# One core, hybrid attention, recurrence and expert block: half of the input projection moved between the expert steps

## The chip, the cores and the metric

The kernel runs on one core of one Trainium2 chip. The metric is the device time of one execution in microseconds (us), the median of several runs. TensorE is called PE below, VectorE DVE, ScalarE ACT, GpSimd POOL and SyncE SP. DMAs are issued by SP, ACT and POOL, each in the order of its own program.

## What is computed

One decoder block on 512 tokens of width 1024, float32 throughout. Tiles are 128 tokens, so there are four.

```
h = rms_norm(x, norm_mix_g)
p = h @ w_in                               # 1024 -> queries, keys, values, gates, recurrence inputs
y_nsa  = nsa_mixer(...)                    # 8 heads x 64, three branches: compressed, selected, window
y_rwkv = rwkv7_mixer(...)                  # 8 heads x 64, a recurrence over the tokens
x = x + concat(y_nsa, y_rwkv) @ w_out
x = x + peer_ffn(rms_norm(x, norm_ffn_g))  # 8 heads x 16 experts of 16384, a row of u and a row of v each
out = rms_norm(x, norm_final_g)
```

In the recurrence every token's input is mixed with the one before it (`p + (prev - p) * mu`), and the state runs from token to token. Attention of a tile needs keys and values of that tile and of those ahead of it; the compressed keys are made from blocks over all 512 tokens. The experts of a token depend on its own row after the mixer.

## The kernel before

**Projection.** `project` (from line 110) is a block of its own. It loads the four tiles of x, scales and turns them into `hT` (1024 x 512), and then works through 22 chunks of 128 columns of `w_in`, in the order of the list `ORDER`: for each chunk a load of 512 KB into a ring of two, 8 matmuls of 512 tokens (line 403), and a copy out of PSUM by ACT (lines 357 to 361). The profile counts two records for each such float32 matmul. For the 14 chunks of the recurrence DVE mixes neighbouring tokens (lines 317 and 319) and SP stores the result to the DRAM tensor `mixed_rows`; the query chunks go to `query_rows`. Between chunks PE also makes the compressed keys and values (lines 386, 393, 396), and at the end the token-major values and gates (line 409).

**Tile 0.** `flow` (from line 413) begins a second block. Its generators `attention(t)`, `recurrence(t)` and `mixed(t)` are the same on PE, ACT and DVE: each `yield` ends a stage, and a tile has 86 stages, which are 35 of attention, 40 of the recurrence and 11 of `mixed` (the product with `w_out`, the residual, the second norm and its transposes). SP first loads the tile's queries and mixed rows back (`tile_in`). For tile 0 all the stages run one after another (`first.all()`). Attention (lines 657 to 686 on PE) ends before the recurrence (lines 709 to 935) begins, and the scratch buffers of attention lie over those of the recurrence. `w_out` is loaded when the step "o" of the recurrence is done. Then the experts of heads 0 and 1 are chosen (queries at line 994, scores at 1002, DVE's top-k at 1579 to 1645).

**The expert loop.** There are 32 heads of tiles, n = 0 to 31, and 16 ticks for each n. In each tick POOL gathers a block of 128 rows of `peer_u` and one of `peer_v` (512 KB each, lines 618 and 629, rings of eight), DVE takes a dot product (line 1660), and every fourth tick PE adds four blocks of v rows with weights (line 1037). Between these, PE makes the queries of head n + 2 (line 994, weights from `in_wq_sk` by SP). `Ahead.until` puts the 86 stages of tiles 1, 2 and 3 between the ticks, by the table `AHEAD`: tile 1 over ticks 0 to 94, tile 2 over 96 to 220, tile 3 over 224 to 348. Every engine follows its own program in order, so a stage that waits holds up what stands behind it on its engine.

## Time and profile before

| | us |
|---|---|
| median of 3 runs (1902.93 to 1911.73) | 1908.53 |
| the profiled execution | 1904.25 |
| its span, first to last instruction | 1902.5 |
| mean granted clock of PE | 0.782 of full |
| PE busy / DVE busy / ACT busy / POOL busy, of the span | 68% / 60% / 25% / 52% |
| moved by DMA | 627.14 MB, 330 GB/s over the span |

The times of the sections below come from the profiled execution, whose span lies 1.75 us under its own time. "Share" of DMA is the mean busy share of the 16 DMA engines, and where many transfers overlap the profile shows it slightly over 1.

### The profile page before, as it was taken

The page shows a single profiled execution, that of the slowest core. Times are in us where ns is not written, and L with a number is a line of the kernel's source. Part 1 is how long each engine was busy: PE and PEld are TensorE (multiplying, and loading weights), DVE is VectorE, ACT ScalarE, POOL GpSimd, SP SyncE. Part 2 cuts the span into 40 slices and gives each one's busy share as a digit, 9 for nine tenths or more (in the row PEclk, how much of TensorE's full clock was granted, in tenths as well). Part 3 has the DMA queues.
Part 4 walks back from the last instruction along what each step waited for, and adds up shares of the span by engine and source line. Part 5 has one row for each costly group of instructions (what it writes and reads, how often), then busy time and mean ns, then how long its engine had stood idle before and what let it go on. Part 6 is the DMA issues. An engine that isn't in the chain of part 4 may idle for free.

```text
span 1902.5 us, 21191 instructions
## 1 busy us (share of the span) xinstructions
PE 1292.1 (68%) x6966; PEld 738.8 (39%) x6966; DVE 1138.1 (60%) x3128; ACT 483.4 (25%) x1516; POOL 987.7 (52%) x1075
## 2 busy tenths in 40 slices
PE   7999878668589758757876588578773344443333
PEld 4545467434366324435642244357531112221000
DVE  3022242387786568768667677687676666666641
ACT  1100541134421234342122254421221112111001
POOL 3000000145665566666665666666666666667763
PEclk9999578858799867778888788788777777667557
DMA  6343101489998999999999999999999999999996
GB/s 212 103 111 89 59 1 77 148 299 339 385 380 339 411 375 409 409 362 394 409 386 408 409 409 409 369 388 403 385 409 409 409 409 404 409 409 410 406 405 231
DMA packets 176652, 627.14 MB, mean 330 GB/s; under 512 B 19744, under 2 KB 28960, under 8 KB 175136
## 3 DMA queue, kind: packets, MB, share of 16 engines
q0 software_dynamic: 147456, 536.94, 72.0%
q1 hardware_dynamic: 27632, 84.97, 12.3%
q10 hardware_dynamic: 1456, 3.88, 0.6%
q8 instruction: 57, 0.93, 0.2%
q14 instruction: 51, 0.42, 0.1%
HBM read 616.80 MB, written 6.82 MB: 328 GB/s over the span
## 4 chain that ended last, share of the span: by engine, by line
DMA 21%; PE 19%; DVE 16%; POOL 12%; issue 7%; ACT 2%; POOLq 0%; ACTq 0%; DVEq 0%
DMA sb<-in_peer_v,sb 16%; DVE sb L1660 7%; PE ps L1037 7%; POOL sb L629 6%; POOL sb L618 6%; DMA sb<-in_peer_u,sb 4%; PE ps L994 3%; PE ps L749 2%; DVE sb L1423 1%; PE ps L657 1%; PE ps L686 1%; DVE sb L1428 1%; PE ps L741 1%; PE ps L882 1%; PE ps L881 1%
## 5 line engine op out<-in xcount | busy, mean ns | idle before, releaser
L618 POOL DMA_INDIRECT sb<-in_peer_u,sb x512 | 485.5, 948 | 543.5 <-DVE sb L1645 350.1
L1660 DVE CUSTOM_DVE_ANT_0 sb<-sb,ps 128x1024 f32<-128x1024 f32 x512 | 619.8, 1215 | 167.3 <-DMA sb<-in_peer_u,sb 165.6
L629 POOL DMA_INDIRECT sb<-in_peer_v,sb x512 | 486.5, 950 | 351.7 <-PE ps L1037 211.4
L1037 PE MATMUL ps<-sb 128*32 128x512 f32 x2048 | 355.3, 827 | 379.1 <-DMA sb<-in_peer_v,sb 378.9
L1037 PEld LDWEIGHTS ps<-sb 128*32 128x32 f32 x2048 | 73.3, 135 | 564.7 <-issue 561.7
L994 PE MATMUL ps<-sb 128*128 128x128 f32 x1024 | 154.4, 318 | 23.0 <-ACT sb L1307 21.9
L994 PEld LDWEIGHTS ps<-sb 128*128 128x128 f32 x1024 | 147.0, 230 | 31.5 <-issue 31.2
L403 PE MATMUL ps<-sb 128*128 128x512 f32 x352 | 152.1, 592 | 0.8 <-DVE sb L271 0.8
L749 PE MATMUL ps<-sb 128*128 128x128 f32 (+1 forms) x960 | 129.3, 295 | 4.1 <-DVE sb L1428 2.4
L749 PEld LDWEIGHTS ps<-sb 128*128 128x128 f32 x960 | 122.3, 208 | 17.0 <-issue 7.5
L1315 ACT ACTIVATE sb<-sb 128x32 f32<-128x32 f32 x512 | 112.5, 307 | 1.0
L657 PE MATMUL ps<-sb 64*128 64x32 f32 (+4 forms) x192 | 83.7, 525 | 30.1 <-DVE sb L1393 25.7
L403 PEld LDWEIGHTS ps<-sb 128*128 128x128 f32 x352 | 66.3, 189 | 84.6 <-issue 83.4
L1393 DVE CUSTOM_DVE_ANT_0 sb<-ps,sb 128x32 f32<-128x32 f32 (+4 forms) x96 | 37.1, 386 | 94.5 <-PE ps L657 63.0
L1130 ACT COPY sb<-ps 128x512 f32<-128x512 f32 x76 | 44.3, 586 | 193.2 <-PE ps L749 70.3
L1423 DVE TENSOR_TENSOR sb<-ps,sb 128x512 f32<-128x512 f32 x56 | 36.6, 685 | 62.6 <-PE ps L749 35.2
L959 PE MATMUL ps<-sb 128*128 128x512 f32 x128 | 67.3, 671 | 6.8 <-DMA sb<-in_w_out 6.0
L1109 ACT COPY sb<-ps 32x128 f32<-32x128 f32 (+4 forms) x96 | 35.2, 367 | 115.7 <-PE ps L669 90.5
L657 PEld LDWEIGHTS ps<-sb 64*128 64x128 f32 x192 | 37.9, 245 | 67.8 <-DVE sb L1393 38.4
L686 PE MATMUL ps<-sb 128*64 128x128 f32 x320 | 60.6, 331 | 0.0
L1295 ACT ACTIVATE sb<-sb 128x16 f32<-128x16 f32 x32 | 9.9, 309 | 196.5 <-DVE sb L1624 196.5
L317 DVE TENSOR_TENSOR sb<-sb 128x512 f32<-128x512 f32 x14 | 9.7, 692 | 82.8 <-ACT sb L361 82.8
(242 smaller groups left out, 1580.6 us busy)
## 6 DMA issues: line engine op xcount, KB each, us to landing
sb<-in_wq_sk SPq DMA_DIRECT2D x64, 576.0 KB, 9.3
sb<-in_w_out SPq DMA_DIRECT2D x8, 2048.0 KB, 12.1
sb<-in_w_ch SPq DMA_DIRECT2D x22, 512.0 KB, 4.0
sb<-in_peer_u,sb POOLq DMA_INDIRECT x512, 9.1
sb<-in_peer_v,sb POOLq DMA_INDIRECT x512, 8.9
sb<-in_x SPq DMA_DIRECT2D x8, 512.0 KB, 6.6
mixed_rows<-sb SPq DMA_DIRECT2D x14, 256.0 KB, 4.4
sb<-mixed_rows SPq DMA_DIRECT2D x4, 896.0 KB, 7.2
```

The source lines that it names most:

```text
L403: mm = pe.matmul(ps[:, i % 2, :], ring[:, i % 2, c, :], hT[:, c, :], start=(c == 0), stop=(c == DC - 1))
L618: pool.indirect_dma_start(u_ring[:, s, :], None, K.peer_u, bass.IndirectOffsetOnAxis(ap=idx[:, n % 4, j:j + 1], axis=0)).then_inc(u_in[s], 16)
L629: pool.indirect_dma_start(v_ring[:, s, :], None, K.peer_v, bass.IndirectOffsetOnAxis(ap=idxT[:, n % 4, g:g + 1], axis=0)).then_inc(v_in[s] ...
L657: pe.matmul(ps[:, B5, 0:width(t, br)], q_t[half, pair, :], keys_, start=True, stop=True).then_inc(score_out, 1)
L686: mm = pe.matmul(dst, K.tok[:, b, at:at + HD], probT[:, j % 2, b * P:(b + 1) * P], start=False, stop=(br == 2 and b == t))
L749: mm = pe.matmul(ps[:, BANK[f"{name}{g}"], c * n:(c + 1) * n], lhs[:, c, :], r_[:, c, :], start=True, stop=True)
L959: mm = pe.matmul(ps[:, B5 + half, :], yT[:, c, :], w_out[:, c, half * 512:(half + 1) * 512], start=(c == 0), stop=(c == DC - 1))
L994: mm = pe.matmul(ps[:, 4, s * P:(s + 1) * P], wq[:, s, c, :], h2T[:, c, :], start=(c == 0), stop=(c == DC - 1))
L1037: mm = pe.matmul(ps[32 * j:32 * j + 32, half, :], block[:, n % 2, 4 * j + q, :], v_ring[:, p % RING, half * 512:(half + 1) * 512], start=F ...
L1315: b = f(block[:, n % 2, g, :], place[:, g % 4, :], ACT.Copy, scale=wT[:, g:g + 1])
L1423: Dr.done(tt(dst[g], bank(BANK[f"{name}{g}"]), over(mask, 4), mul), f"{by or name}{g}")
L1660: ttr(out=u_ring[:, s, :], in0=u_ring[:, s, :], in1=flat(ps[:, 2:4, :]), scale=1.0, scalar=0.0, op0=mul, op1=add, accum_out=z[:, n % 2, j: ...
```

## The change

**Buffers and blocks.** `project` is gone as a block of its own, and its steps stand in `flow` as one more generator. The projection's buffers, and a set of attention buffers for tile 0 (`near`), lie over the rings of u and v, and tile 0's attention uses PSUM banks 0, 1, 2, while the recurrence uses 5, 6, 7.

**Front.** The first two tiles of x are turned, then the chunks run. All 22 are loaded through a ring of three and multiplied for tokens 0 to 255 alone; only `CKC` and `CVC` (the inputs of the compressed keys and values) take all 512 tokens. The mixed rows of tile 0 stay in SBUF. The order of the chunks puts those of the recurrence first. After 16 chunks the function `opening` pairs each of the last 6 chunks and the 4 token-major tiles with a stage of the recurrence of tile 0, and then each of the 35 stages of attention with one of the 30 stages that the recurrence has left.

**Later.** The 20 chunks that are left for tokens 256 to 511 are loaded again, on ACT's queue, into a ring of two, and multiplied between the ticks (`project_later`), two stages for each, one stage every third tick from tick 4 on. The second stage of each stores its result (queries, mixed rows) or copies it into the keys.

**Others.** In the recurrence the products AkT, RbT and RkT come later in the order, for every tile. The experts of head 1 are chosen in ticks 0 and 1 and no longer ahead of the loop. The mixed rows of tile 2 are loaded when the loop is at n = 11.

```
+    ORDER = ([CR + 12, CR + 13, CR + 4, CR + 5, CKC, CVC, CR + 6, CR + 7] + [CR + c for c in (8, 9, 10, 11, 0, 1, 2, 3)]
+             + [CKS, CKW, CQ, CQ + 1, CQ + 2, CQ + 3])
+    FRONT = 16
...
+    def due_later(n, tick):
+
+        return min(max((16 * n + tick - 4) // 3 + 1, 0), 2 * len(LATER))
...
+    def opening(project, attention, recurrence, mixed):
+
+        for _ in range(FRONT):
+            next(project)
+        for _ in project:
+            next(recurrence)
+        for _ in attention:
+            next(recurrence, None)
+        for _ in recurrence:
+            pass
+        for _ in mixed:
+            pass
...
+                    for hT, at in ((hT_a, 0), (hT_b, HALF)) if chunk in (CKC, CVC) else ((hT_a, 0),):
+                        for c in range(DC):
+                            mm = pe.matmul(ps[:, b, at:at + HALF], ring[:, i % 3, c, :], hT[:, c, :],
+                                           start=(c == 0), stop=(c == DC - 1))
...
+            def project_later(ahead):
+                for j, chunk in enumerate(LATER):
+                    b = later_bank(ahead.run)
+                    pe.wait_ge(w2_ring_in[j % 2], 16 * (j // 2) + 16)
+                    free(b)
+                    for c in range(DC):
+                        mm = pe.matmul(ps[:, b, 0:HALF], ring2[:, j % 2, c, :], hT_b[:, c, :],
+                                       start=(c == 0), stop=(c == DC - 1))
+                    mm.then_inc(out2, 1)
+                    held[b] = kept2, j + 1
+                    yield
+                    yield
...
-            first = Ahead(before(0))
-            first.all()
...
+            opening(project(), attention(0), recurrence(0), mixed(0))
...
+                        act.wait_ge(mixed2, rw_later[chunk] + 1)
+                        act.dma_start(K.m_dram[2:4, :, c * P:(c + 1) * P].rearrange("t p n -> p t n"),
+                                      mx2.rearrange("p (t n) -> p t n", n=P)).then_inc(m2_stored, 16)
+                    if j + 2 < len(LATER):
+                        load_later(j + 2)
...
+                        dve.wait_ge(kept2, j + 1)
+                        if w:
+                            dve.wait_ge(m2_stored, 16 * w)
+                        tt(mx2, st2[:, 0:HALF], st2[:, 1:HALF + 1], ALU.subtract).then_inc(shifted2, 1)
```

How the order of the instructions changes on PE, at the three places that the prediction speaks of. First the end of the front, before: PE's rows where the attention of tile 0 ends and its recurrence begins (L657 is a score, L666 and L669 are transposes of probabilities, L682 and L686 products with the values; L716 to L749 belong to the recurrence).

```order
L682 MATMUL ps<-sb 64x128
L669 MATMUL ps<-sb 128x128
L686 MATMUL ps<-sb 64x128 x2
L716 MATMUL ps<-sb 128x128 x8
L723 MATMUL ps<-sb 8x128 x4
L731 MATMUL ps<-sb 128x128 x4
L709 MATMUL ps<-sb 128x128 x4
L773 MATMUL ps<-sb 128x512
L709 MATMUL ps<-sb 128x128 x8
L741 MATMUL ps<-sb 128x128 x24
```

In the changed kernel the first stages of the recurrence (L682, L689, L697, L675, L742) stand between the last chunks (L554, now of 256 tokens) and the token-major tiles (L585).

```order
L554 MATMUL ps<-sb 128x256 x32
L682 MATMUL ps<-sb 128x128 x8
L689 MATMUL ps<-sb 8x128 x4
L554 MATMUL ps<-sb 128x256 x8
L697 MATMUL ps<-sb 128x128 x4
L554 MATMUL ps<-sb 128x256 x8
L675 MATMUL ps<-sb 128x128 x4
L554 MATMUL ps<-sb 128x256 x16
L585 MATMUL ps<-sb 128x280 x8
L742 MATMUL ps<-sb 128x512
L585 MATMUL ps<-sb 128x280 x8
```

Then, further on in the changed kernel, a stage of attention (L623, L632, L635, L648, L652) alternates with one of the recurrence (L715, L675, L707). Before, both were separate stretches.

```order
L623 MATMUL ps<-sb 128x128
L635 MATMUL ps<-sb 128x128
L648 MATMUL ps<-sb 64x128
L675 MATMUL ps<-sb 128x128 x8
L623 MATMUL ps<-sb 128x128
L635 MATMUL ps<-sb 128x128
L652 MATMUL ps<-sb 64x128
L707 MATMUL ps<-sb 128x128 x8
L623 MATMUL ps<-sb 128x32
L632 MATMUL ps<-sb 32x128
```

The third place is the expert loop on PE in ticks 14 to 20 or so, with attention of tile 1 between (L983 and L989 are the two small products that turn indices and weights). Nothing of the projection stood here before; now a chunk of 8 matmuls (L597) stands between two stages.

```order
L648 MATMUL ps<-sb 64x128
L983 MATMUL ps<-sb 128x16
L597 MATMUL ps<-sb 128x256 x8
L623 MATMUL ps<-sb 128x256
L635 MATMUL ps<-sb 128x128 x2
L652 MATMUL ps<-sb 64x128 x2
L623 MATMUL ps<-sb 128x32
L632 MATMUL ps<-sb 32x128
L652 MATMUL ps<-sb 64x128 x2
L989 MATMUL ps<-sb 128x16
```

## Rows read from the trace of the kernel before

**Rows 1.** The page, 40 slices of 47.6 us: busy tenths, granted clock, DMA, GB/s.
```profile
PE   7999878668589758757876588578773344443333
...
PEclk9999578858799867778888788788777777667557
DMA  6343101489998999999999999999999999999996
GB/s 212 103 111 89 59 1 77 148 299 339 385 380 339 411 375 409 409 362 394 409 386 408 409 409 409 369 388 403 385 409 409 409 409 404 409 409 410 406 405 231
```
**Rows 2.** Windows of the front: stretch, its length, busy us of each engine, clock, DMA share, GB/s.
```profile
17.30:177.00 159.70, 159.67 (x424) 74.66 (x425) 29.15 (x52) 14.41 (x25) 1.75 (x4) 1.00 0.45 124
177.00:196.00 19.00, 14.97 (x64) 11.63 (x62) 4.81 (x16) 2.85 (x10) 0.00 (x0) 1.00 0.13 40
196.00:241.00 45.00, 40.01 (x120) 22.19 (x120) 11.38 (x80) 24.35 (x105) 0.00 (x0) 0.51 0.13 51
241.00:262.80 21.80, 11.49 (x46) 8.31 (x46) 10.17 (x19) 14.40 (x38) 0.00 (x0) 0.51 0.00 0
262.80:331.00 68.20, 60.59 (x499) 53.03 (x499) 23.14 (x36) 15.11 (x29) 0.00 (x0) 0.92 0.10 41
331.00:346.50 15.50, 15.38 (x32) 6.53 (x32) 1.40 (x3) 1.58 (x4) 0.00 (x0) 0.91 0.65 248
346.50:369.50 23.00, 8.47 (x44) 7.72 (x44) 10.95 (x40) 5.87 (x11) 0.00 (x0) 0.74 0.13 51
```
**Rows 3.** Timeline of PE: start, us, what, records, idle before and its end.
```profile
17.33 44.99 PE L403 MATMUL ps<-sb 128*128 128x512 f32 x104 [0.78 <-DVE sb L271]
...
65.60 7.25 PE L386 MATMUL ps<-sb 128*128 128x64 f32 x64
...
176.65 15.32 PE L409 MATMUL ps<-sb 128*128 128x280 f32 x64
196.09 0.41 PE L657 MATMUL ps<-sb 64*128 64x32 f32 x2 [4.11 <-DMA sb<-query_rows]
```
**Rows 4.** Windows, the middle of the attention of tile 0.
```profile
206.00:239.00 33.00, 32.51 (x98) 17.50 (x98) 8.53 (x59) 20.60 (x90) 0.00 (x0) 0.50 0.00 1
```
**Rows 5.** Timeline of POOL: gathers of u that begin n = 0, 8, 16, 24, and the last.
```profile
369.56 1.12 POOL L618 DMA_INDIRECT sb<-in_peer_u,sb  x1 [350.12 <-DVE sb L1645]
...
751.18 0.94 POOL L618 DMA_INDIRECT sb<-in_peer_u,sb  x1 [0.30 <-issue]
...
1129.04 0.93 POOL L618 DMA_INDIRECT sb<-in_peer_u,sb  x1 [0.30 <-issue]
...
1500.34 0.94 POOL L618 DMA_INDIRECT sb<-in_peer_u,sb  x1 [0.31 <-issue]
...
1848.29 0.93 POOL L618 DMA_INDIRECT sb<-in_peer_u,sb  x1 [0.30 <-DVE sb L1660]
```
**Rows 6.** Windows of the loop: n = 4, then n = 0 to 7, 8 to 15, 24 to 31.
```profile
551.00:603.00 52.00, 44.37 (x352) 34.43 (x344) 39.69 (x101) 9.72 (x32) 30.20 (x32) 0.93 0.90 344
...
369.00:751.00 382.00, 283.77 (x1630) 170.59 (x1630) 273.97 (x816) 127.46 (x416) 224.09 (x236) 0.79 0.94 363
751.00:1129.00 378.00, 272.37 (x1650) 159.56 (x1650) 271.42 (x758) 120.59 (x370) 243.80 (x256) 0.81 1.01 398
...
1500.00:1848.00 348.00, 146.86 (x762) 59.51 (x762) 219.82 (x565) 44.22 (x177) 239.54 (x255) 0.64 1.03 408
```
**Rows 7.** Timeline of POOL: the ninth gather of u.
```profile
388.76 0.94 POOL L618 DMA_INDIRECT sb<-in_peer_u,sb  x1 [9.38 <-DVE sb L1660]
```
**Rows 8.** DMA issues of the whole run: count, KB each, median us from issue to landing.
```profile
sb<-in_wq_sk SPq DMA_DIRECT2D x64, 576.0 KB, 9.3
...
sb<-in_w_ch SPq DMA_DIRECT2D x22, 512.0 KB, 4.0
...
mixed_rows<-sb SPq DMA_DIRECT2D x14, 256.0 KB, 4.4
```

More of the change, by code:

```diff
@@ new lines, in flow, with width @@
+    Fin_d = Steps(sem("final_dve_step"), ["eps", "rstd", "out"])
+    keys = Steps(sem("top_key_step"), [f"{n}{s}" for n in ("max", "idx", "cut", "max2", "idx2", "index") for s in range(2)])
+    R = Steps(sem("route_step"), ["cand", "best", "pos", "cut", "best2", "pos2", "row", "col", "hit",
+                                  "val", "sum", "idx", "by_row"])
+    G = Steps(sem("gelu_step"), ["sq", "poly", "arg", "sum_inv", "gate", "half", "wt", "by_row"])
+    def width(t, br):
+        return 32 if br == 0 else (t + 1) * P
@@ new lines, in opening, with __init__, until @@
+    def opening(project, attention, recurrence, mixed):
[9 more added lines that the diff above has]
+            pass
+    class Ahead:
+        def __init__(self, stages, due_):
+            self.stages, self.run, self.due = stages, 0, due_
+        def until(self, n, tick):
+            while self.run < self.due(n, tick):
+                next(self.stages)
+                self.run += 1
@@ L790, in recurrence @@
                 yield
-                pair("AkT", kT, aT)
-                for g in GR:
-                    read(f"AkT{g}", Dr)
-                yield
                 for g in GR:
@@ L822, in recurrence @@
                     read(f"X4T{g}", Ar)
-                yield
-                pair("RkT", kT, rT)
-                for g in GR:
-                    read(f"RkT{g}", Dr)
                 yield
@@ L851, in recurrence @@
                     turn(f"TT{g}", Tm[g])
+                yield
+                pair("AkT", kT, aT)
+                for g in GR:
+                    read(f"AkT{g}", Dr)
                 yield
@@ L894, in recurrence @@
                 yield
+                w("rT")
+                pair("RbT", bT, rT)
+                for g in GR:
+                    read(f"RbT{g}", Dr)
+                yield
                 for g in GR:
@@ L903, in recurrence @@
                     read(f"TT_2{g}", Ar)
+                yield
+                pair("RkT", kT, rT)
+                for g in GR:
+                    read(f"RkT{g}", Dr)
                 yield
@@ L1049, in _ @@
                 scores(n)
-                index_rows(n)
-            ahead = Ahead(tile for t in range(1, NT) for tile in before(t))
+            index_rows(0)
+            ahead = Ahead((stage for t in range(1, NT) for stage in before(t)), due)
+            later_half = Ahead(project_later(ahead), due_later)
             for n in range(N + 2):
                 for tick in range(16):
-                    if tick == 0 and 2 <= n + 1 < N:
+                    if tick == (0 if n else 2) and n + 1 < N:
                         index_rows(n + 1)
@@ L1517, in recurrence @@
                 yield
+                masked(RbT, "RbT", K.m_from)
+                yield
+                yield
+                masked(RkT, "RkT", K.m_from)
                 yield
@@ L1716, in _ @@
                         gelu(n - 1, tick)
-                    if tick == 1 and 2 <= n + 1 < N:
+                    if n == 0 and tick < 2:
+                        for part in range(5):
+                            (best_keys, route)[tick](1, part)
+                    if tick == (1 if n else 2) and n + 1 < N:
                         keep_rows(n + 1)
```

996 lines of the change are left out of this document (553 added, 443 removed), and 29 rows, old and new, of tables (Ar, Dr, Pr).

## The prediction

> **What bounds the kernel now.** I read the page's 40 slices first, to see where the DMA engines are full. They are nearly idle for the first eight slices, and from the ninth on they are busy nine tenths or more at up to 409 GB/s [rows 1]. So there are two regimes: a front of some 370 us in which no expert row is fetched, and a loop that moves memory. The POOL timeline gives the border. The first gather of u is issued at 369.56 us and the last at 1848.29 us, 1478.7 us for 512 steps, and the kernel ends 54 us later [rows 5]. The last eight heads, where nothing else runs, take 348 us at a DMA share of 1.03 and 408 GB/s: 2.72 us a step is what memory allows [rows 5, 6]. The heads of tiles 1 and 2 take 378 and 371 us, those of tile 0 take 381.6 us [rows 5].
>
> Then the windows of the front, cut at its stages, to see which engine sets each [rows 2]. PE is busy all of the 159.7 us of the chunks at full clock. After that it waits 4.1 us for the queries to come back from DRAM [rows 3]. The attention of tile 0 takes 45.0 us with PE busy 40.0 us at a clock of 0.51, the first stages of the recurrence 21.8 us with PE half idle, and the rest of it 68.2 us with PE busy 60.6 us at 0.92. The product with w_out takes 15.5 us, and norm, queries and choice of experts 23.0 us. In the front the bound is PE, or a chain of small steps through PE, ACT and DVE. In the loop it is DMA, with PE close behind in places: in n = 4 PE is busy 44.4 of 52 us at 0.93 while the DMA share falls to 0.90 [rows 6].
>
> A measurement of this kernel can tell about 0.5% (9.5 us) from no change.
>
> **The change part by part.** The sum is made against the profiled execution's own time, 1904.25 us; the median shown is 4.3 us above it, 0.2%.
>
> *The front, rebuilt from its stages.*
> - Start. The first chunk begins at 17.33 us [rows 3]. Now only two tiles of x are turned ahead of it, but the second lands behind two weight loads. I take 14.5 us; it lies between 12.5 and 18.
> - Chunks. 104 records of 512 tokens take 44.99 us, 0.433 us each, and a chunk has 16: 6.92 us [rows 3]. With 256 tokens a chunk should take half, 3.46 us, since the weight loads (74.7 us of 159.7) are hidden and stay so [rows 2]. 20 x 3.46 + 2 x 6.92 = 83.0 us.
> - The compressed part stays: 7.25 us for L386 [rows 3] and about 1 us behind it. The token-major tiles stay: 15.3 us [rows 3].
> - The turning of tiles 2 and 3 now stands between chunks, and goes back and forth between PE and DVE: 5 us.
> - The first ten stages of the recurrence now stand between chunks. Their chain of 21.8 us is hidden under 36 us of chunks and token-major tiles; what remains is PE's own work, 11.49 x 0.51 = 5.9 us at full clock [rows 2].
> - The 4.1 us for the queries go, and some 2 us take their place: attention waits for the gates' tanh.
>
> Side by side begins at 14.5 + 83.0 + 8.3 + 15.3 + 5 + 5.9 + 2 = 134.0 us.
> - Side by side. At full clock attention is 40.01 x 0.51 = 20.4 us of PE and the rest of the recurrence 60.59 x 0.92 = 55.7 us [rows 2], together 76.1 us. ACT's 24.4 + 15.1 and DVE's 11.4 + 23.1 us fit beneath. The clock is the open quantity. In 33 us of attention PE was busy 32.5 us and was still granted 0.50, that is 1.2 GHz [rows 4]; in the recurrence it got 0.92. With small attention matmuls a quarter of the work I take 0.85: 89.5 us, and 10 us for 30 changes between stages at a third of a us each. 99.5 us, where the parts took 45.0 + 68.2. Bounds: 86 us at full clock, 160 us at 0.51 all through.
>
> The Trainium skill ("TensorE: Matmul & The Clock Gate", on the clock gate) says that the throttled rate is the default and that sustained activity releases it. By that rule the stretch, which leaves PE no long pause, would run at full clock in 86 us, and the sum below would be 13.5 us lower. The trace does not agree in its attention stretch [rows 4].
> - w_out and the rest: 15.5 + 23.1 us as before, since w_out is asked for when the step "o" is done and some ten pairs of stages still follow. If that cover is missing it costs up to 8 us.
>
> First gather at 134.0 + 99.5 + 38.6 = 272.1 us, against 369.6: **97.5 us gained**, between 35 and 120.
>
> *The first steps.* Head 1's choice no longer stands ahead of the first dot product. Before, POOL stood 9.4 us at its ninth gather for that [rows 7]. The same DVE work now comes behind the first two dots: 2 us gained (0 to 5).
>
> *The loop, n = 0 to 7.* Added DMAs: 20 loads of 512 KB (10.5 MB); 14 stores of mixed rows and 4 of queries, 128 KB each (2.4 MB); 8 copies of 64 KB (0.5 MB). 13.4 MB at 409 GB/s are 33 us. They stand on ACT's queue, and SP's and POOL's queues keep theirs. A load is asked for nine ticks (over 20 us) ahead; loads of 576 KB in the loop land after 9.3 us [rows 8], so PE does not wait for it. The store is followed three ticks (8 us) later by DVE's wait for it, while stores took 4.4 us in an idle front [rows 8]: close, and behind that wait stand the dot products.
>
> Added on PE: 20 x 3.46 = 69 us at full clock, 87 us at 0.79. PE is busy 284 of 382 us there [rows 6], so 371 of some 420 us would be busy. In the head that is already bound by PE (n = 4) and its neighbours, a head gains 2.7 chunks = 9.2 us of PE against 4.4 us of DMA; the difference, 5 us in each of three heads, surfaces. In n = 0 and 1 the DMA engines have room for some 9 us. ACT gets 20 copies and issues (some 30 us beside 127 busy), DVE 28 operations (13 us beside 274): hidden, as both have over 100 us free [rows 6]. Sum: 33 + 15 - 9, about **40 us lost**. Bounds: 15 us, if the bytes fit into the share that is missing in n = 0 to 7 (0.94 of 1.03, 33 us), and 128 us, if each chunk takes 3.46/0.79 = 4.4 us and 2 us for its bank, and nothing hides.
>
> The skill ("DMA: Bandwidth & Descriptors", measured bandwidth) advises transfers of at least 1 MiB for three quarters of the peak; by that alone the added bytes would go at 60% and cost 55 us instead of 33. Here the 576 KB loads run inside a stream of 408 GB/s [rows 6, 8], so the trace does not bear it out.
>
> *The rest.* Tiles 1 to 3 do the same work. The later AkT, RbT and RkT shorten chains that only tile 0 feels: nothing, at most 3 us. The mixed rows of tile 2 are asked for some ticks ahead of their use at tick 146: nothing; if late, up to 10 us. n = 8 and later run as before.
>
> Sum: 1904.25 - 97.5 - 2 + 40 = 1844.75, say **1845 us**.
>
> **The rivals.**
> 1. *Full clock side by side* (the skill's rule, as a mechanism of this kernel: the recurrence's full-width matmuls stand within a few us of every attention stage and keep the clock up). For it: 0.92 to 1.00 wherever wide matmuls are dense [rows 2]. Against it: [rows 4]. 86 us instead of 99.5: 1831 us.
> 2. *They take turns.* Each stage waits for the copy that ACT or DVE makes behind the other stream's, and the stretch takes what both took, 113 us: 1858 us. Against it: both engines have half their time free.
> 3. *PE becomes the bound in n = 0 to 7.* Half of what a chunk takes on PE surfaces beyond the DMA's 33 us. For it: n = 4 [rows 6], and a chunk is one burst longer than a tick allows. 75 us lost instead of 40: 1880 us.
> 4. *Half clock side by side*, as in attention now: 160 us: 1905 us, no change.
> 5. *Slower: nothing of a later chunk hides.* Each holds bank 6 between two transposes of attention, PE waits for ACT's copy, DVE for the store, and both rings of gathers run dry. 128 us in n = 0 to 7: 1933 us. It decides from 5.0 us a chunk on, where 20 chunks eat the 99.5 us gained. Against it: 100 us of idle PE [rows 6].
>
> **How the numbers follow.** Chances: the forecast 0.59, rival 1 0.10, rival 2 0.06, rival 3 0.15, rival 4 0.06, rival 5 0.04. The forecast's own spread is 1820 to 1879 (front 85 to 107 us gained, loop 25 to 60 us lost). The range takes in rivals 1, 2 and 3 and leaves out 4 and 5 and the tails: 1815 to 1890. Faster by over 0.5%: 0.90; within 0.5%: 0.06; slower: 0.04.
>
> **What would show it.** The first gather of u near 272 us; the first attention score near 134; a half chunk of 16 records in 3.46 us; a clock near 0.85 side by side. In the loop, n = 0 to 7 near 420 us instead of 382 with a DMA share near 1, and n = 8 to 31 unchanged. The prediction is wrong if the first gather comes after 300 us, if heads 0 to 7 take over 450 us, or if PE or DVE wait long for later chunks, their loads or stores.

## The result, and the profile after

The changed kernel takes 1877.78 us (median of 4 runs, 1876.47 to 1882.73), the kernel before 1910.13 us beside it (4 runs, 1902.93 to 1916.44). The ratio is 0.9843 with a 95% interval of 0.9807 to 0.9878: faster by 30 us (37 to 23 by the interval), where 63 were forecast against the median. The profiled execution took 1877.90 us, the forecast for it was 1844.75. The time lies inside the range given and the sign is right. The gain is a little under half of the forecast, and the time is close to what rival 3 gave (1880 us).

First the page's 40 slices of the changed kernel, now 46.9 us each (busy tenths of PE, granted clock in tenths, DMA share in tenths, GB/s).

```profile
PE   6999867986888788658875787578754435444333
...
PEclk9999876797979878778888798788787766566667
DMA  5430338898879999999999999999999999999996
GB/s 207 135 115 1 132 108 291 297 398 323 324 265 378 393 366 354 410 384 384 379 414 409 409 408 409 371 380 381 413 409 409 409 409 390 409 409 409 409 408 235
```

Against [rows 1], the loop begins in the sixth slice instead of the eighth. But its first ten slices run at 265 to 398 GB/s. PE is busy eight tenths in most of them. The timeline of POOL says when the heads n = 0, 8, 16 and 24 begin, and when the last gather of u goes out:

```profile
271.63 1.12 POOL L501 DMA_INDIRECT sb<-in_peer_u,sb  x1 [252.22 <-DVE sb L1817]
...
718.00 0.93 POOL L501 DMA_INDIRECT sb<-in_peer_u,sb  x1 [0.30 <-issue]
...
1102.69 0.94 POOL L501 DMA_INDIRECT sb<-in_peer_u,sb  x1 [0.30 <-issue]
...
1473.82 0.94 POOL L501 DMA_INDIRECT sb<-in_peer_u,sb  x1 [0.30 <-issue]
...
1821.95 0.94 POOL L501 DMA_INDIRECT sb<-in_peer_u,sb  x1 [0.30 <-DVE sb L1832]
```

With [rows 5] this is the whole account. The front is 97.9 us shorter (271.63 against 369.56). Heads 0 to 7 are 64.8 us longer (446.4 against 381.6) and heads 8 to 15 are 6.8 us longer (384.7 against 377.9). Heads 16 to 31 and the 54 us at the end are the same within 0.2 us. -97.9 + 64.8 + 6.8 is -26.3 us, and the two profiled executions differ by 26.35.

**The front.** The timeline of PE in the changed kernel (start, us, records, idle before and what ended it). L554 is a chunk in front, L623 a score, L928 the product with w_out, L965 the queries' product with the keys of the experts.

```profile
16.38 9.36 PE L554 MATMUL ps<-sb 128*128 128x256 f32 x32 [0.88 <-DVE sb L1465]
...
38.39 32.86 PE L554 MATMUL ps<-sb 128*128 128x256 f32 x144 [0.78 <-DVE sb L1465]
...
139.96 0.26 PE L623 MATMUL ps<-sb 64*128 64x32 f32 x1 [0.21 <-DVE sb L1525]
...
231.63 16.10 PE L928 MATMUL ps<-sb 128*128 128x512 f32 x32 [0.87 <-ACT sb L1166]
...
267.23 6.75 PE L965 MATMUL ps<-sb 128*128 128x128 f32 x32 [5.29 <-DMA sb<-in_wq_sk]
```

A record of 256 tokens takes 32.86/144 = 0.228 us, so a chunk of 16 takes 3.65 us where 3.46 was forecast. Attention starts at 139.96 us, 6 us late. The last row is a new wait: PE stands 5.3 us for a load of the queries' weights.

The windows of the changed kernel (stretch, length, busy us of PE, PEld, DVE, ACT and POOL with their instructions, granted clock, DMA share, GB/s). In order: the chunks, the first 76 us side by side, all of side by side, what follows up to the first gather; then n = 3, n = 4, n = 0 to 7, n = 8 to 15, n = 24 to 31.

```profile
16.40:140.00 123.60, 120.28 (x597) 101.98 (x597) 44.18 (x128) 28.90 (x74) 2.63 (x4) 0.99 0.44 144
140.00:216.00 76.00, 75.12 (x564) 61.36 (x564) 29.68 (x109) 32.44 (x117) 0.00 (x0) 0.96 0.00 1
140.00:231.60 91.60, 85.16 (x602) 66.77 (x603) 33.75 (x117) 40.93 (x142) 0.00 (x0) 0.91 0.14 55
231.60:271.60 40.00, 28.93 (x96) 18.88 (x97) 10.97 (x40) 4.19 (x8) 0.00 (x0) 0.76 0.26 96
413.60:484.60 71.00, 50.29 (x320) 34.58 (x318) 47.66 (x114) 23.52 (x62) 31.62 (x32) 0.76 0.85 314
484.60:551.10 66.50, 55.20 (x357) 44.43 (x352) 38.08 (x97) 9.74 (x36) 30.00 (x32) 0.84 0.82 299
271.60:718.00 446.40, 353.48 (x1896) 234.39 (x1894) 279.11 (x820) 133.90 (x446) 224.46 (x237) 0.81 0.90 337
718.00:1102.70 384.70, 278.72 (x1686) 161.32 (x1686) 278.00 (x779) 123.56 (x379) 243.41 (x257) 0.80 1.00 394
1473.80:1822.00 348.20, 149.47 (x762) 61.35 (x762) 220.22 (x566) 44.22 (x177) 239.83 (x255) 0.64 1.02 407
```

Side by side takes 91.6 us at a clock of 0.91 (forecast 99.5 at 0.85). PE is busy in 75.1 of the first 76 us, at 0.96.

**The loop.** In n = 0 to 7 PE is busy 353.5 us instead of 283.8 [rows 6]. The DMA share is 0.90, not the value near 1 that was forecast, and the rate *fell* from 363 to 337 GB/s although bytes were added. So it isn't the added bytes that fill this stretch. In n = 3 and n = 4, with 0.85 and 0.82, the DMA engines have the most room. The page's groups give the price of a chunk on PE, 84.8/20 = 4.24 us in the loop (L597):

```profile
L554 PE MATMUL ps<-sb 128*128 128x256 f32 x384 | 89.0, 392 | 2.6 <-DVE sb L1465 1.7
...
L597 PE MATMUL ps<-sb 128*128 128x256 f32 x320 | 84.8, 425 | 1.1 <-DVE sb L1591 0.9
```

Its DMA issues (count, KB each, median us from issue to landing) show the later loads on ACT's queue with 8.8 us. That is the range of the 576 KB loads of [rows 8].

```profile
sb<-in_wq_sk SPq DMA_DIRECT2D x64, 576.0 KB, 7.7
...
sb<-in_w_ch SPq DMA_DIRECT2D x22, 512.0 KB, 4.4
sb<-in_w_ch ACTq DMA_DIRECT2D x20, 512.0 KB, 8.8
```

Who waits longest in 271.6 to 718 us of the changed kernel (us in total, times, longest):

```profile
POOL sb L512 <- PE ps L1010: 101.4, 20, 11.2
DVE sb L1535 <- ACT sb L1099: 69.8, 14, 8.5
POOL sb L501 <- DVE sb L1832: 58.9, 33, 11.6
```

and the two waits of POOL in 369 to 751 us of the kernel before:

```profile
POOL sb L629 <- PE ps L1037: 66.0, 17, 12.3
...
POOL sb L618 <- DVE sb L1660: 35.5, 35, 9.4
```

POOL may issue a gather of v when PE is done with the rows that lie in its buffer, and a gather of u when DVE has made its dot product. Both waits grew, by 35 and 23 us. The new one between them is DVE's: at L1535 it waits for ACT's copy of a later chunk (L1099), and the dot products stand behind it on DVE. One such stop, in n = 3, on PE (L715 is the recurrence, L1010 adds the rows of v),

```profile
458.13 3.45 PE L965 MATMUL ps<-sb 128*128 128x128 f32 x16 [2.27 <-ACT sb L1368]
461.43 1.95 PE L715 MATMUL ps<-sb 128*128 128x128 f32 x16
463.21 1.95 PE L965 MATMUL ps<-sb 128*128 128x128 f32 x16
465.00 3.62 PE L597 MATMUL ps<-sb 128*128 128x256 f32 x16
468.45 1.95 PE L715 MATMUL ps<-sb 128*128 128x128 f32 x16
...
473.78 1.93 PE L1010 MATMUL ps<-sb 128*32 128x512 f32 x16
```

and on DVE and POOL in the same stretch:

```profile
459.44 1.21 DVE L1832 CUSTOM_DVE_ANT_0 sb<-sb,ps 128x1024 f32<-128x1024 f32 x1
...
469.15 0.43 DVE L1535 TENSOR_TENSOR sb<-sb 128x256 f32<-128x256 f32 x1 [8.49 <-ACT sb L1099]
...
470.02 1.21 DVE L1832 CUSTOM_DVE_ANT_0 sb<-sb,ps 128x1024 f32<-128x1024 f32 x1
```

```profile
463.86 0.94 POOL L501 DMA_INDIRECT sb<-in_peer_u,sb  x1 [0.30 <-issue]
475.96 0.94 POOL L512 DMA_INDIRECT sb<-in_peer_v,sb  x1 [11.16 <-PE ps L1010]
```

PE works from 458 to 471 us nearly without a gap. The chunk comes at its turn, at 465.0, and is done at 468.6. Only then can ACT copy, and only then does DVE get past L1535. PE's own rows of v come at 473.78, and POOL has issued nothing for 11.2 us. Two readings fit this stop. Either PE is full, or the order makes DVE stand, and DVE's dots are what the rest waits for. The rows alone don't separate them.

### The profile page after: what moved, and what is told of

Its sections match the earlier page's. It is cut to its first block, busy times and chain, and to the rows that moved or that the text cites. A ratio compares the mean times of both kernels' runs of the same rounds, so it can differ in the third digit from the quotient of the medians.

```text
span 1876.2 us, 22134 instructions
## 1 busy us (share of the span) xinstructions
PE 1283.9 (68%) x7318; PEld 797.9 (43%) x7318; DVE 1143.9 (61%) x3184; ACT 486.1 (26%) x1554; POOL 988.2 (53%) x1075
## 4 chain that ended last, share of the span: by engine, by line
DMA 21%; PE 16%; DVE 10%; POOL 8%; issue 5%; ACT 2%; POOLq 0%; ACTq 0%; DVEq 0%
DMA sb<-in_peer_v,sb 14%; DMA sb<-in_peer_u,sb 6%; PE ps L1010 6%; DVE sb L1832 5%; POOL sb L512 4%; POOL sb L501 4%; PE ps L965 3%; PE ps L715 2%; PE ps L623 1%; ACT sb L1376 1%; PE ps L973 1%; PE ps L707 0%; PE ps L842 0%; PE ps L841 0%; DVE sb L1591 0%
## 5 line engine op out<-in xcount | busy, mean ns | idle before, releaser
L1010 PE MATMUL ps<-sb 128*32 128x512 f32 x2048 | 356.0, 828 | 355.4 <-DMA sb<-in_peer_v,sb 355.3
L1010 PEld LDWEIGHTS ps<-sb 128*32 128x32 f32 x2048 | 72.4, 136 | 541.7 <-issue 538.1
L965 PE MATMUL ps<-sb 128*128 128x128 f32 x1024 | 157.4, 322 | 25.6 <-ACT sb L1368 19.4
L965 PEld LDWEIGHTS ps<-sb 128*128 128x128 f32 x1024 | 150.2, 235 | 35.1 <-issue 34.6
L715 PE MATMUL ps<-sb 128*128 128x128 f32 (+1 forms) x960 | 125.1, 287 | 0.6 <-DVE sb L1591 0.6
L715 PEld LDWEIGHTS ps<-sb 128*128 128x128 f32 x960 | 118.2, 201 | 12.8 <-issue 9.9
L623 PE MATMUL ps<-sb 64*128 64x32 f32 (+4 forms) x192 | 74.1, 470 | 25.6 <-DVE sb L1561 25.3
L554 PE MATMUL ps<-sb 128*128 128x256 f32 x384 | 89.0, 392 | 2.6 <-DVE sb L1465 1.7
L597 PE MATMUL ps<-sb 128*128 128x256 f32 x320 | 84.8, 425 | 1.1 <-DVE sb L1591 0.9
L554 PEld LDWEIGHTS ps<-sb 128*128 128x128 f32 x384 | 74.5, 196 | 15.5 <-issue 2.7
L597 PEld LDWEIGHTS ps<-sb 128*128 128x128 f32 x320 | 67.4, 216 | 20.6 <-issue 10.3
L928 PE MATMUL ps<-sb 128*128 128x512 f32 x128 | 66.2, 660 | 5.6 <-DMA sb<-in_w_out 4.7
L1749 DVE MAX8 sb<-sb 128x8 f32<-128x128 f32 x64 | 15.5, 283 | 71.9 <-ACT sb L1351 71.9
```

What stands on the lines that cost most here:

```text
L554: mm = pe.matmul(ps[:, b, at:at + HALF], ring[:, i % 3, c, :], hT[:, c, :], start=(c == 0), stop=(c == DC - 1))
L597: mm = pe.matmul(ps[:, b, 0:HALF], ring2[:, j % 2, c, :], hT_b[:, c, :], start=(c == 0), stop=(c == DC - 1))
L623: pe.matmul(ps[:, BS, 0:width(t, br)], B.q[half, pair, :], keys_, start=True, stop=True).then_inc(score_out, 1)
L715: mm = pe.matmul(ps[:, BANK[f"{name}{g}"], c * n:(c + 1) * n], lhs[:, c, :], r_[:, c, :], start=True, stop=True)
L928: mm = pe.matmul(ps[:, B5 + half, :], yT[:, c, :], w_out[:, c, half * 512:(half + 1) * 512], start=(c == 0), stop=(c == DC - 1))
L965: mm = pe.matmul(ps[:, 4, s * P:(s + 1) * P], wq[:, s, c, :], h2T[:, c, :], start=(c == 0), stop=(c == DC - 1))
```

## The experiments

All are edits of the changed kernel. Each takes one of the suspects away: PE's products (e1), the loads (e2), DVE's wait (e3, e8), all three (e4), two of the three (e12), their place in the loop (e5, e9), or what happens in front (e7, e11). The step lengths are read from POOL's timeline, as above; "gather" is the first gather of u.

| kernel | gather | n = 0 to 7 | n = 8 to 15 | median us | ratio to before, 95% |
|---|---|---|---|---|---|
| before | 369.6 | 381.6 | 377.9 | 1910.1 | |
| after | 271.6 | 446.4 | 384.7 | 1877.8 | 0.9843 (0.9807 to 0.9878) |
| e1 one matmul | 272.1 | 406.0 | 384.0 | 1835.5 | 0.9592 (0.9548 to 0.9636) |
| e2 no loads | 271.6 | 443.0 | 384.7 | 1872.5 | 0.9806 (0.9760 to 0.9852) |
| e3 mixing later | 271.4 | 431.0 | 382.6 | 1860.1 | 0.9743 (0.9695 to 0.9790) |
| e4 all three out | 270.4 | 389.8 | 378.8 | 1820.7 | 0.9519 (0.9479 to 0.9558) |
| e5 spread | 272.9 | 425.7 | 380.2 | 1853.3 | 0.9722 (0.9667 to 0.9778) |
| e6 = e3 + e5 | 271.1 | 427.9 | 382.6 | 1855.3 | 0.9713 (0.9666 to 0.9761) |
| e7 in turn | 293.8 | 445.7 | 384.6 | 1894.3 | 0.9919 (0.9897 to 0.9940) |
| e8 no mixing | 273.0 | 428.5 | 381.9 | 1855.3 | 0.9717 (0.9674 to 0.9760) |
| e9 spread, later | 271.3 | 423.6 | 390.2 | 1856.3 | 0.9718 (0.9685 to 0.9750) |
| e10 = e3 + e9 | 274.1 | 424.2 | 389.4 | 1856.4 | 0.9706 (0.9676 to 0.9736) |
| e11 all in front | 341.8 | 389.3 | 380.1 | 1886.0 | 0.9870 (0.9830 to 0.9910) |
| e12 loads only | 270.8 | 405.1 | 380.4 | 1829.9 | 0.9569 (0.9553 to 0.9585) |

Heads 16 to 23 take 367 to 375 us in all of them, heads 24 to 31 348 to 349 us, though nothing in them was changed. I therefore take no difference of 4 us in one stretch as a finding by itself. n = 0 to 7 repeats more closely: the loop is the same in the changed kernel and e7 (446.4 and 445.7 us), and in e4 and e11 (389.8 and 389.3 us). By the intervals of the ratios, a kernel's time against before is uncertain by 3 to 11 us.

### e1: one matmul of eight

```
-                    for c in range(DC):
+                    for c in range(1):
                         mm = pe.matmul(ps[:, b, 0:HALF], ring2[:, j % 2, c, :], hT_b[:, c, :],
-                                       start=(c == 0), stop=(c == DC - 1))
+                                       start=True, stop=True)
```

> Leaves out 7 of the 8 matmuls of each of the 20 later chunks, so the values for tokens 256 to 511 are incomplete; loads, copies, mixing and stores stay. The changed kernel takes 446.4 us for its first 128 steps (first gather of u to the 129th), against 381.6 before, and 1878 us in all. Theory PE (the added time of TensorE surfaces, because it is nearly full in these heads): the stretch falls to 405 to 415 us, the time to about 1840. Theory wait (DVE stands still until ACT has copied the chunk that PE has only just begun): it falls nearly as much, since the wait gets shorter with the chunk, and DVE's wait for the copy goes from 69.8 to under 30 us. Theory DMA (the added bytes): no change, 440 us or more.

Heads 0 to 7 take 406.0 us instead of 446.4, and the kernel 1835.5 us. So PE's products, with all that waits behind them, cost 40 us. They are 7/8 of 84.8 us, so half of what they take on PE is on the path. Its window, and DVE's wait for the copy in it:

```profile
272.10:678.10 406.00, 303.68 (x1619) 182.27 (x1619) 282.06 (x829) 135.43 (x448) 224.92 (x237) 0.76 0.96 368
```

```profile
DVE sb L1535 <- ACT sb L1099: 31.7, 11, 5.4
```

The DMA share rose to 0.96 and the rate from 337 to 368 GB/s with the same bytes: memory had been waiting. DVE's wait fell with the chunk, from 69.8 to 31.7 us. So e1 alone can't tell a full PE from DVE's wait for the late chunk. e8 and e12 can, and they are compared under e12.

### e2: the later loads left out

```
-                    pe.wait_ge(w2_ring_in[j % 2], 16 * (j // 2) + 16)
+                    pe.wait_ge(w2_ring_in[j % 2], 16)
...
-                    if j + 2 < len(LATER):
-                        load_later(j + 2)
```

> Leaves out 18 of the 20 weight loads of the later chunks, 9.4 MB, and multiplies with the two that are loaded, so the values for tokens 256 to 511 are other ones; PE, ACT and DVE do the same work. Theory DMA: the stretch of 446.4 us falls by 23 us (9.4 MB at 409 GB/s) to about 423, the time to about 1855. Theories PE and wait: it falls by 0 to 8 us, since the DMA share in n = 3 and 4 is only 0.82 to 0.85.

443.0 us instead of 446.4, and 1872.5 us in all. 18 loads, 9.4 MB, are gone, and 3.4 us of the stretch (5.3 by the medians, whose intervals overlap) come back where those bytes at 409 GB/s are 23 us. As long as PE is that full, the loads run in time that memory has to spare.

### e3: DVE mixes one stage later

```
-        return min(max((16 * n + tick - 4) // 3 + 1, 0), 2 * len(LATER))
+        return min(max((16 * n + tick - 4) // 3 + 1, 0), 2 * len(LATER) + 1)
...
+                    if j and LATER[j - 1] >= CR:
+                        store_mixed(LATER[j - 1])
                     act.wait_ge(out2, j + 1)
...
                 for j, chunk in enumerate(LATER):
+                    yield
                     if chunk >= CR:
...
-                    yield
+                yield
```

> The whole computation, with DVE's mixing of a later chunk moved one stage (3 ticks) behind its matmuls, and ACT's store one stage further. Theory wait: DVE's 69.8 us of waiting for the copy go to under 10, the dots run on, the stretch of 446.4 us falls by 20 us or more, the time to about 1855. Theory PE: DVE's wait goes but PE is as full as before, and the rings of v run dry instead: the stretch falls by 5 us or less. Theory DMA: nothing.

431.0 us instead of 446.4 and 1860.1 us in all: 15 to 18 us come back. The waits of e3 in its n = 0 to 7:

```profile
POOL sb L512 <- PE ps L1011: 88.2, 17, 13.2
...
DVE sb L1568 <- PE ps L624: 39.9, 11, 9.8
...
DVE sb L1542 <- ACT sb L1108: 3.0, 2, 2.8
```

DVE's wait for the copy went from 69.8 to 3.0 us (L1542 is the mixing now). But only a quarter of it came back as time. DVE now stands where it needs a score from PE (L1568, 39.9 us). Much of the 69.8 us was PE being late, seen at the first place where DVE needed PE.

### e4: products, loads and mixing all out

```
-                    pe.wait_ge(w2_ring_in[j % 2], 16 * (j // 2) + 16)
+                    pe.wait_ge(w2_ring_in[j % 2], 16)
...
-                    for c in range(DC):
+                    for c in range(1):
...
-                        act.wait_ge(mixed2, rw_later[chunk] + 1)
+                        act.wait_ge(kept2, j + 1)
...
-                        tt(mx2, st2[:, 0:HALF], st2[:, 1:HALF + 1], ALU.subtract).then_inc(shifted2, 1)
-                        dve.wait_ge(shifted2, w + 1)
-                        stt(out=mx2, in0=mx2, scalar=K.vec[:, V_MU + c:V_MU + c + 1], in1=st2[:, 1:HALF + 1],
-                            op0=mul, op1=add).then_inc(mixed2, 1)
```

> Leaves out 7 of 8 matmuls of each later chunk, 18 of the 20 weight loads and DVE's mixing; only small matmuls, copies and stores stay. It prices the whole later half. All theories: the stretch falls to about 385 us, near the 381.6 us before, and the time to about 1815; what e1, e2 and the stretch without mixing give alone should add up to it if the costs are separate, and to more than it if they hide behind each other.

389.8 us and 1820.7 us in all. The three suspects together are 56.6 us of n = 0 to 7 (446.4 - 389.8) and 57 us of the median. What is left over the kernel before is 8.2 us in n = 0 to 7; the stores, copies and the reordered recurrence are still in it.

### e5: other ticks, spread over n = 0 to 7

```
-        return min(max((16 * n + tick - 4) // 3 + 1, 0), 2 * len(LATER))
+        at = 16 * n + tick
+        first = min(max((at - 4) // 2 + 1, 0), 18)
+        rest = max((at - 84) // 2 + 1, 0)
+        return min(first + rest, 2 * len(LATER))
```

> The whole computation, with the later chunks moved out of the ticks of tile 1's recurrence: nine chunks in ticks 4 to 38, none in 40 to 83, eleven from tick 84 on, one stage every second tick. Theory PE: in n = 3 to 5, where the changed kernel takes 71.0, 66.5 and 62.1 us against 55.6, 52.3 and 50.2 before, the heads fall back to near the old values, part of it comes back in n = 0 to 2 and 5 to 8, and the kernel gains 10 to 25 us: about 1858. Theory wait: the chunks wait less for PE where PE is less full, but DVE still waits 3.5 us and more for each: gain of 5 to 15 us. Theory DMA: no change.

Nine chunks run in ticks 4 to 38, none while n = 3 and 4 are at their fullest, and the rest from tick 84. 425.7 us instead of 446.4, 1853.3 us in all. The two heads show it: n = 3 falls from 71.0 to 54.8 us and n = 4 from 66.5 to 56.5, while n = 1 rises from 59.6 to 66.2 and n = 7 from 50.8 to 57.6. The window of n = 0 to 7 in e5:

```profile
272.90:698.60 425.70, 342.63 (x1891) 230.67 (x1889) 280.58 (x827) 134.90 (x448) 222.94 (x237) 0.84 0.93 353
```

### e6: e3 and e5 together

```
+        first = min(max((at - 4) // 2 + 1, 0), 18)
+        rest = max((at - 84) // 2 + 1, 0)
+        return min(first + rest, 2 * len(LATER) + 1)
...
+                    if j and LATER[j - 1] >= CR:
+                        store_mixed(LATER[j - 1])
```

> Both e3 (mixing one stage later) and e5 (chunks out of the recurrence's ticks). If waiting and fullness of PE are separate costs, the gains add: about 1840. If the one is only the form in which the other shows, the gain is that of the better of the two, about 1855.

1855.3 us, as e5 alone. e5 had not emptied DVE's wait for the copy. In its n = 0 to 7 it still was

```profile
DVE sb L1538 <- ACT sb L1102: 54.8, 12, 10.9
```

and in e6 no row of a wait for that copy is left. If DVE's wait had a fixed price of its own, the 15 us of e3 would come on top of e5's 21. They don't: with the chunks spread, the same wait costs nothing that shows.

### e7: attention to its end, then the recurrence

```
         for _ in attention:
-            next(recurrence, None)
+            pass
```

> The whole computation, with tile 0's attention run to its end before the rest of its recurrence, as before the change; all else as in the changed kernel. It prices the side by side. The changed kernel takes 91.7 us from the first attention score to the first product with w_out. Expected by the rows of before: 45.0 + 68.2 = 113 us, so about 21 us more, with the clock near 0.5 in the attention part; time about 1899. If attention in itself does not lower the clock, only its start without wide matmuls around did, it takes 100 us or less.

1894.3 us, 15 us (by the ratios) to 16.5 us (by the medians) above the changed kernel; in the profile the first gather is 22.2 us later (293.8). From the first score to the product with w_out it takes 114.3 us (140.17 to 254.44) against 91.7 side by side. Two windows of e7, in its attention:

```profile
140.00:185.00 45.00, 40.06 (x128) 22.58 (x130) 12.44 (x82) 25.95 (x112) 0.00 (x0) 0.55 0.00 1
163.00:185.00 22.00, 22.00 (x72) 11.77 (x74) 4.25 (x29) 12.52 (x53) 0.00 (x0) 0.50 0.00 1
```

and the changed kernel in the same 22 us:

```profile
163.00:185.00 22.00, 22.00 (x140) 17.38 (x140) 8.65 (x34) 8.77 (x36) 0.00 (x0) 0.91 0.00 1
```

PE counts as busy for all 22.0 us in both. In e7 it does 72 matmul records at half clock, side by side 140 at 0.91.

### e8: the mixing left out

```
-                        act.wait_ge(mixed2, rw_later[chunk] + 1)
+                        act.wait_ge(kept2, j + 1)
                         act.dma_start(K.m_dram[2:4, :, c * P:(c + 1) * P].rearrange("t p n -> p t n"),
-                                      mx2.rearrange("p (t n) -> p t n", n=P)).then_inc(m2_stored, 16)
+                                      st2[:, 1:HALF + 1].rearrange("p (t n) -> p t n", n=P)).then_inc(m2_stored, 16)
...
-                        dve.wait_ge(kept2, j + 1)
-                        if w:
-                            dve.wait_ge(m2_stored, 16 * w)
-                        tt(mx2, st2[:, 0:HALF], st2[:, 1:HALF + 1], ALU.subtract).then_inc(shifted2, 1)
```

> Leaves out DVE's mixing of the later chunks (the unmixed chunk is stored), so DVE neither works nor waits for them; PE, ACT and the loads stay. Theory wait: as e3 or a little better, the stretch of 446.4 us falls by 20 to 30 us. Theory PE: by 5 us or less, and POOL's wait for PE stays near 101 us.

428.5 us and 1855.3 us in all, 18 to 23 us below the changed kernel and no more than 5 below e3, which still mixes. So it is the place of the wait that cost, and hardly DVE's 28 operations.

### e9: other ticks again, and e10: e9 with the mixing later

```
+        first = min(max((at - 4) // 6 + 1, 0), 12)
+        rest = max((at - 83) // 2 + 1, 0)
+        return min(first + rest, 2 * len(LATER))
```

> The whole computation. Only the six chunks that tile 2's attention needs (keys and queries) stand in ticks 4 to 82, a stage every sixth tick; the other 14 stand from tick 83 on, a stage every second tick, where tile 1's own stages are over. e5 gained 21 us in the first 128 steps but paid 6.6 us in n = 1 and 6.8 us in n = 7. Theory PE: n = 1 to 4 get back near 50, 40, 58 and 55 us, and n = 5 to 8 pay; altogether a few us better than e5: 1845 to 1855. If from tick 84 on PE or memory is full as well, it is no better than e5 (1853) and may be worse, as the mixed rows of tile 2 come later.

For e10 the last line ends in `2 * len(LATER) + 1`, and e3's edit is added:

```
+        return min(first + rest, 2 * len(LATER) + 1)
...
+                    if j and LATER[j - 1] >= CR:
+                        store_mixed(LATER[j - 1])
```

> As e9 with DVE's mixing one stage later. e6 showed that over e5 this adds nothing (427.9 against 425.7 us). With 14 mixed chunks so close behind each other it could count again: then 5 us better than e9. Theory that the wait is only the form in which a full PE shows: same as e9 within 3 us.

1856.3 and 1856.4 us: the same as e5 within what these runs can tell. Here the last chunks run in n = 8. n = 0 to 7 is 2 us shorter than in e5, and n = 8 to 15 is 10 us longer. n = 0 to 7 takes 424 to 428 us under each of these placings.

### e11: all tokens in front after all

```
-                    for hT, at in ((hT_a, 0), (hT_b, HALF)) if chunk in (CKC, CVC) else ((hT_a, 0),):
+                    for hT, at in ((hT_a, 0), (hT_b, HALF)) if i >= 4 else ((hT_a, 0), (hT_a, HALF)):
```

on top of e4's edit.

> Prices the move itself. It is e4 (later half cut down to small matmuls, copies and stores) with the 8 matmuls for tokens 256 to 511 of every chunk put back in front, their results unused; the first four chunks take the first 256 tokens twice. The values for tokens 256 to 511 are not the reference's. PE's work in front grows by 20 x 3.5 = 70 us. Theory that the move pays only the difference of 70 us in front and the 57 us which the later half costs in the loop: first gather near 341 us, time 1820.7 + 70 = 1891, so that of the 32 us which the change gains over before only some 13 come from moving the projection, and the rest from the stages side by side.

The first gather is at 341.8 us, 71.4 later than in e4, and the loop is as in e4 (389.3 against 389.8). 1886.0 us: 65 above e4, 8 above the changed kernel, and 23 below the kernel before. By the ratios it is 5 us above the changed kernel, and the two intervals overlap (0.9830 to 0.9910, 0.9807 to 0.9878). This splits the change. Moving the products, loads and mixing costs 57 us in the loop and saves 65 in front, so it pays 5 to 8 us, which isn't clear of noise. Even that is an upper estimate: e11 keeps the small matmuls, copies and stores of the later half in the loop, and n = 0 to 7 takes 7.7 us longer in it than before the change. If these are the move's too, it pays nothing. The rest of the gain doesn't need the move.

### e12: the loads alone

```
-                    for c in range(DC):
+                    for c in range(1):
...
-                        act.wait_ge(mixed2, rw_later[chunk] + 1)
+                        act.wait_ge(kept2, j + 1)
...
-                        tt(mx2, st2[:, 0:HALF], st2[:, 1:HALF + 1], ALU.subtract).then_inc(shifted2, 1)
```

> e4 with the 18 weight loads put back: one matmul of eight, no mixing on DVE, all loads. The values for tokens 256 to 511 are not the reference's. e2 showed the bytes at 3.4 us of the first 128 steps while PE was nearly full. Here PE has room. If the bytes only hid behind PE, they now cost up to 9.4 MB at 409 GB/s = 23 us and the stretch takes 400 to 413 us, the time 1835 or more. If memory has room in these heads in any case, the stretch stays at 390 to 396 us, the time at 1820 to 1828, and the 16 us between e1 (406.0) and e4 (389.8) are DVE's.

405.1 us, 15.3 over e4, from which it differs by the 18 loads alone, and 0.9 under e1, from which it differs by the mixing alone. By the medians it is 9 us over e4 and 6 us under e1. So with PE light the loads cost 9 to 15 us, where they cost 3.4 (stretch) to 5.3 us (medians) in e2. The mixing costs 1 to 6 us instead of 18 to 23. The direction is the same in both measures. The sizes are uncertain by some 4 us each, and the intervals of e12 and e4 touch.

Four of the runs also take the full PE and DVE's wait apart. All have the loads, and they differ by 7/8 of the products and by the mixing alone. n = 0 to 7 in us, the median in brackets:

| | one matmul of eight | all eight |
|---|---|---|
| no mixing | 405.1 (1829.9), e12 | 428.5 (1855.3), e8 |
| mixing | 406.0 (1835.5), e1 | 446.4 (1877.8), changed kernel |

The products cost 23 to 25 us where DVE doesn't wait for them, and 40 to 42 where it does. So of e1's 40 us, 23 are PE's time by itself. The other 17 need both, long products and a mixing that stands right behind them.

## Why the prediction was right and where it was wrong

**The front: right, 97.9 us against 97.5.** Its parts missed in both directions and met, so that it agrees within half a us is luck. Attention began 6 us late: the first chunk 2 us later than the 14.5 taken, and 5% more for a record of half the width. Side by side gave 8 us back (91.6 against 99.5), since the clock was 0.91 and not 0.85. What follows took 40.0 instead of 38.6 us, with a wait of 5.3 us for a load in it. Rival 2 took the sum of both, 113 us, for side by side. In turn they do take 114.3 us (e7), but side by side 91.6: the two streams don't take turns. Rival 4 (half clock) is out.

Rival 1 is nearly there. The clock was 0.96 for 76 us, close to the full clock, and the stretch took 91.6 us where rival 1 said 86. It is what the Trainium skill's rule ("TensorE: Matmul & The Clock Gate", on what's actually happening) gives, that sustained activity releases the throttle. Attention by itself speaks against that rule, in [rows 4] and again in e7: PE busy 22.0 of 22.0 us and granted 0.50. The same page of the Trainium skill says (on PE-mode transpose) that full clock doesn't engage for transposes. Attention has a transpose between every score and its product, 16 of the 72 records of e7's 22 us (L632 and L635), so the rows are compatible with that; no run here told transposes from small products.

**The first steps: 2 us gained.** They lie inside the 446.4 us and weren't separated. n = 0 takes 36.1 us before, 37.4 in the changed kernel and 33.5 in e4, so such a gain is possible and not shown.

**The loop: this is the step that failed.** Forecast: 33 us of bytes, 15 of PE, 9 back, +40 in all, DMA share near 1. Measured: +64.8 us in n = 0 to 7 at a share of 0.90, and +6.8 in n = 8 to 15. The mechanism taken, that memory bounds the loop and PE surfaces in three heads, was the wrong way round. Rival 3 described the bound: PE, and what queues on it, bounds n = 0 to 7, and half of a chunk's time on PE surfaces. That its 75 us lost are near the measured 71.6 (64.8 + 6.8) is partly luck, as it also kept the 33 us of bytes, and the loads alone cost 3 to 15. Going up from e4, one part at a time:

381.6 (before) + 8.2 (e4) + 15.3 (loads, e12) + 0.9 (mixing, e1 over e12) + 40.4 (products, after over e1) = 446.4 us.

The sum holds in this order only. With e8 as the step after e12 the last two terms are 23.4 (products) and 17.9 (mixing).

- *PE, sized 15 us: 23 by itself, 40 with DVE's wait behind it.* The products' busy time was forecast well, 87 us at a clock of 0.79, and measured as 84.8. What surfaces was not. I compared the busy sum over the eight heads (371 of 420 us) and let 5 us surface in each of three heads. But PE works through its queue in order, and even at 50.3 of 71.0 us busy in n = 3 there are stretches like 458 to 471 us with no room. A chunk put there delays the rows of v, the score and the copy behind it. n = 1, which was to have room, also grew, from 49.9 to 59.6 us. The room was memory's alone. The kernel before shows PE as full there as in n = 4, 41.7 of 49.9 us at a granted clock of 0.67:

```profile
405.70:455.60 49.90, 41.67 (x171) 23.40 (x171) 38.14 (x144) 23.41 (x88) 26.26 (x29) 0.67 0.86 305
```

- *Bytes, sized 33 us (23 of them the 18 loads): 3 to 15 for those loads.* It seems to depend on who is the bound: 3.4 us of the stretch in e2, with PE full, and 15.3 us in e12. Each alone, taken out of the changed kernel, gives 40.4 (products), 17.9 (mixing) and 3.4 (loads), 61.7 together, and all three at once 56.6. That these lie near each other doesn't mean that the costs are separate. The 17 us which products and mixing share are counted twice in 61.7, and the 12 us of the loads that hide beside a full PE are not in it. The sum of separate terms was the wrong form.
- *DVE's wait, sized as hidden: 15 to 18 us, of the 40 above.* The prediction looked at the store before the mixing. DVE waited for ACT's copy, 69.8 us in 14 waits. With short products the mixing costs 0.9 us of this stretch (e1 over e12), and with the chunks spread moving it gives nothing (e6). So the wait has no price of its own. It costs where a long chunk comes late on a full PE and DVE's dots stand behind the mixing of that chunk.
- *Heads 8 to 15, sized at nothing: +6.8 us.* The mixed rows of tile 2 are loaded there now. They are 1.4 MB with one more load, 3.5 us at 409 GB/s. But e4 has the same two loads there and takes 378.8 us, 0.9 over the kernel before, so they don't explain it. The first 19.2 us of n = 8 do for the most part (changed kernel, kernel before, e4):

```profile
718.00:737.20 19.20, 17.20 (x83) 8.74 (x83) 18.09 (x61) 8.07 (x24) 10.24 (x11) 0.77 0.80 282
```

```profile
751.20:770.40 19.20, 12.68 (x64) 5.52 (x68) 13.93 (x47) 6.43 (x20) 13.96 (x15) 0.82 1.03 408
```

```profile
660.20:679.40 19.20, 12.75 (x65) 5.60 (x67) 15.69 (x52) 7.06 (x22) 13.71 (x15) 0.80 1.03 411
```

  PE is busy 17.2 us instead of 12.7, and the rate is 282 GB/s instead of 408, which is worth 5.9 us of that time (an estimate from these rows). POOL stands 6.2 us at 725.14 for PE's rows of v. This is PE's backlog from n = 7, so it belongs to the same failed step.

The loads of 512 KB landed after 8.8 us, and the 18 of them cost 3.4 to 15.3 us. The Trainium skill ("DMA: Bandwidth & Descriptors", measured bandwidth) advises transfers of at least 1 MiB. By the prediction's estimate from that (60% of the rate) the added bytes would take 55 us and these 18 loads 38. The runs don't agree with that inside this stream.

**What the gain is made of.** By e11, the move of the projection is worth at most 5 to 8 us, and all else 23 to 25. Most of that is attention and recurrence side by side: by e7 it is worth 15 to 17 us of the time and 22 us of the front. The rest is small changes of order in front that weren't taken apart. With the chunks spread (e5) the loop gives back 21 us, and that kernel, at 1853.3 us and 0.9722 (0.9667 to 0.9778), is faster than both. e6, e9 and e10 equal it.

**What stays open.** The 8.2 us that e4's n = 0 to 7 has over the kernel before: 20 small matmuls, 18 stores to DRAM and 8 copies within SBUF (2.9 MB, 7 us at 409 GB/s), 20 copies on ACT and the reordered recurrence are in it, and none was tried alone. The clock in n = 4 fell from 0.93 to 0.84. It is 0.85 in e4 too, where n = 4 takes 57.5 us against 52.3 before and PE is busy 49.0 us, so the products alone didn't bring it down. How much of PE's time is clock wasn't separated.

## What to carry to other kernels

When work moves under a loop that one resource bounds, don't add the new work's price on each resource. Lay each engine's load beside the others in the heads where it will stand, and price the move by the fullest in-order queue there, with what waits behind it. Here bursts of 4 us cost half of their time on average, and a third with DVE's mixing taken away, even though PE's sum for the eight heads showed a hundred us free. Where a moved piece has a schedule of its own, its ticks are the first thing to vary: the same work at other ticks was worth 21 us here.

A long wait is no price. 69.8 us of waiting was worth 15 us when removed, because much of the same lateness appeared at the next place where that engine needed PE. And a cost found by taking one part out is shared with whatever waits for that part: only the four runs with and without each of the two told PE's 23 us from the 17 of DVE's wait.

## What the runs showed of the hardware

Busy time doesn't tell the clock. Attention alone kept PE busy 22.0 of 22.0 us at 0.50 (1.2 GHz) and did 72 matmul records. With a stage of full-width matmuls behind each stage of attention, the same 22 us ran at 0.91 and held 140 records (e7 and the changed kernel). In both, chunks and token-major tiles had run right ahead of it, at a clock of 0.99 up to 140 us in the changed kernel. In e7 it fell in attention, and the window behind it, 185 to 255 us, has 0.84.

The price of a transfer is that of the room it finds: 9.4 MB cost 3 to 5 us beside a full PE (e2, not clear of noise) and 9 to 15 us beside a light one (e12 over e4), against 23 us at the full rate of 409 GB/s. The 512 KB loads took 4.4 us to land in the front and 8.8 us in the loop's stream.
